# The first layer's shift and scale modulations computed by TensorE matmuls instead of VectorE passes

## What was changed

The 16 panels go to a free stretch of memory with a place for each, in a layout with the contraction on the partitions, and are loaded without waiting for one another. The two vectors are loaded as 16 columns, to which ScalarE applies silu. TensorE multiplies each panel in eight fp32 matmuls with two moving columns: two panels before the sums of squares, fourteen after. VectorE copies the 32 result columns out of PSUM. All projections and later modulations are as they were.

```diff
+    c_col, o = place("c_col", o, 2 * KT)
+    mod_w, o = place("mod_w", o, FIRST_MODS * D)          # FIRST_MODS = 2 * KT = 16
...
     @block.sync
-        sp.dma_start(silu_c[:, :], c_in.broadcast_to([P, 2 * D])).then_inc(c_loaded, 16)
-        for s in range(SLOTS):
-            sp.dma_start(col(raw, s, D), mod_panels[s, :, :]).then_inc(first_loaded[s], 16)
+        sp.dma_start(c_col[:, :], c_cols).then_inc(cols_loaded, 16)
+        def first_weights(start, end):
+            for n in range(start, end):
+                sp.dma_start(col(mod_w, n, D), first_mod[n, :, :]).then_inc(first_loaded[n], 16)
+        first_weights(0, 2)
         for dst, src in ((x, x_in), (ident, ident_in), (iota, iota_in), (mask, mask_in), (gfin, g_final),
                          (vec, vecs)):
             sp.dma_start(dst[:, :], src).then_inc(consts_loaded, 16)
-        with sp.Fori(1, NEXT_G) as i:
-            for s in range(SLOTS):
-                sp.wait_ge(first_used[s], i)
-                sp.dma_start(col(raw, s, D), mod_panels[i * SLOTS + s, :, :]).then_inc(first_loaded[s], 16)
-        for s in range(SLOTS):
-            sp.wait_ge(first_used[s], NEXT_G)
+        first_weights(2, FIRST_MODS)
...
     @block.tensor
+        def first_modulation(n):
+            pe.wait_ge(first_loaded[n], 16)
+            for kk in range(KT):
+                last = mm(bank[3][:, 2 * n:2 * n + 2], col(col(mod_w, n, D), kk, P), col(c_col, kk, 2),
+                          start=(kk == 0), stop=(kk == KT - 1))
+            last.then_inc(first_mods, 1)
+        pe.wait_ge(c_ready, 1)
+        first_modulation(0)
+        first_modulation(1)
         pe.wait_ge(ones_ready, 1)
         pe.wait_ge(consts_loaded, CONSTS * 16)
         for kk in range(KT):
             add_squares(1, kk, 2)
+        for n in range(2, FIRST_MODS):
+            first_modulation(n)
...
     ScalarE
-        act.wait_ge(c_loaded, 16)
-        nc.scalar.activation(silu_c[:, :], silu_c[:, :], ACT.Silu).then_inc(c_ready, 1)
+        act.wait_ge(cols_loaded, 16)
+        nc.scalar.activation(c_col[:, :], c_col[:, :], ACT.Silu).then_inc(c_ready, 1)
...
     VectorE
-        dve.wait_ge(c_ready, 1)
-        with dve.Fori(0, NEXT_G) as i:
-            for s in range(SLOTS):
-                dve.wait_ge(first_loaded[s], (i + 1) * 16)
-                modulation(V, col(raw, s, D), col(waste0, s, D), i * SLOTS + s, first_used[s])
-        for s in range(SLOTS):
-            dve.wait_ge(first_used[s], NEXT_G)
         dve.wait_ge(consts_loaded, CONSTS * 16)
+        dve.wait_ge(first_mods, FIRST_MODS)
+        order.step(V.tensor_copy(modv[:, 0:2 * FIRST_MODS], bank[3][:, 0:2 * FIRST_MODS]))
         carry(dve)
```

More of the change, by code:

```diff
@@ L74 @@
 MOD_G = OWN_G + NEXT_G
+FIRST_MODS = 2 * KT
 _groups = (("ccx", 2 * KT), ("cb", KT), ("qkvf", 4 * KT), ("gates", 3 * KT),
@@ L122, with build @@
 DFT = DFT_S + 2 * 2 * TS
-def build(nc, panels, closing, mod_panels, rows, x_in, c_in, vecs, g_final, k_cache, v_cache, bias_in, mask_in, dft_in,
+def build(nc, panels, closing, first_mod, mod_panels, rows, x_in, c_in, c_cols, vecs, g_final, k_cache, v_cache, bias_in, mask_in, dft_in,
           sub_keys, ident_in, iota_in, y_out, new_k, new_v):
@@ L165, in build @@
     u_lo, o = place("u_lo", o, KT * T, F32R)
+    bias_at = o
     bias, o = place("bias", o, 2 * 2 * TS)
@@ L180, in build @@
     mod_raw, _ = place("mod_raw", kc_at, 2 * D)
-    waste0, _ = place("waste0", gate2_at, SLOTS * D, BF16)
     branch, _ = place("branch", prob_at, SLOTS * T)
@@ L189, in build @@
     ms, o = place("ms", o, T)
-    rstd, _ = place("rstd", o, T)
+    rstd, o = place("rstd", o, T)
+    c_col, o = place("c_col", o, 2 * KT)
+    mod_w, o = place("mod_w", o, FIRST_MODS * D)
+    assert o <= bias_at
     act_t, o = place("act_t", arena, SEATS * TD)
@@ L244, in build @@
     consts_loaded = sem("consts_loaded")
-    first_loaded = [sem(f"first_loaded{s}") for s in range(SLOTS)]
-    first_used = [sem(f"first_used{s}") for s in range(SLOTS)]
+    first_loaded = [sem(f"first_loaded{n}") for n in range(FIRST_MODS)]
+    first_mods = sem("first_mods")
     mod_loaded = [sem(f"mod_loaded{b}") for b in range(2)]
@@ L250, in build @@
     c_loaded = sem("c_loaded")
+    cols_loaded = sem("cols_loaded")
     panel_loaded = [sem(f"panel_loaded{s}") for s in range(SLOTS)]
@@ L496, in _ @@
                     sp.wait_ge(mod_used[b], n * 2 + s // 2 + 1)
-                    sp.dma_start(col(mod_raw, b, D), mod_panels[(n + NEXT_G) * SLOTS + s, :, :]
+                    sp.dma_start(col(mod_raw, b, D), mod_panels[n * SLOTS + s, :, :]
                                  ).then_inc(mod_loaded[b], 16)
@@ L883, in _ @@
             shift_input(l, 0)
-            act.wait_ge(c_loaded, (l + 2) * 16)
+            act.wait_ge(c_loaded, (l + 1) * 16)
             nc.scalar.activation(silu_c[:, :], silu_c[:, :], ACT.Silu).then_inc(c_ready, 1)
@@ L1742 @@
     w_mod = a["w_mod"].reshape(DEPTH, D, N_MOD * KT, P).transpose(0, 2, 3, 1)
-    blocks = [w_mod[0, :2 * KT]]
+    blocks = []
     for l in range(DEPTH):
@@ L1803 @@
         "closing": np.concatenate(closing),
+        "first_mod": columns(a["w_mod"][0][:, :2 * D]),
         "mod_panels": mod_panels,
@@ L1807 @@
         "c_in": np.concatenate([a["c_ctx"], a["c"][0]])[None],
+        "c_cols": np.stack([a["c_ctx"], a["c"][0]]).reshape(2, KT, P).transpose(2, 1, 0).reshape(P, 2 * KT),
         "vecs": vecs,
```

## The program it belongs to

```python
mod_ctx = (silu(c_ctx) @ w_mod[l] + b_mod[l]).reshape(N_MOD, 1, 1, D_MODEL)    # N_MOD = 6, D_MODEL = 1024
mod_lat = (silu(c) @ w_mod[l] + b_mod[l]).reshape(-1, N_MOD, D_MODEL)
shift1, scale1, gate1, shift2, scale2, gate2 = mod
h = rmsnorm(x, g_mix) * (1 + scale1) + shift1
z = h @ w_in           # and so on: convolution, attention, Fourier mixer, PEER feed-forward
```

## The kernel as it stood

| | |
|---|---|
| time, median of 3 runs | 3239.12 us (3238.4 to 3239.33) |
| span of the profiled execution | 3237.2 us |
| mean granted TensorE clock | 0.979 of full |
| TensorE matmuls busy | 3049.3 us, 94% |
| VectorE busy | 2347.3 us, 73% |
| ScalarE / GpSimd busy | 33% / 39% |
| DMA, mean | 232 GB/s |

### One profiled run, no edit

The page is one execution under the profiler, slowest core; times in us unless marked ns, Lnnn a source line. Parts: engine busy times, 40 slices in busy tenths (PEclk is TensorE's granted clock), DMA queues, the critical chain, the costliest instruction groups (busy, mean ns, idle before and its releaser), DMA issues.

```text
span 3237.2 us, 59582 instructions
## 1 busy us (share of the span) xinstructions
PE 3049.3 (94%) x20002; PEld 2873.3 (89%) x20004; DVE 2347.3 (73%) x4241; ACT 1078.8 (33%) x1951; POOL 1248.7 (39%) x819
## 2 busy tenths in 40 slices
PE   3999989899899999999989999998999999999998
PEld 3999978799899999889979998797989999988897
DVE  6389563478988667998845985435899885689887
ACT  3323432335443222123333343223455332211232
POOL 0333321347950233444413332132588203344552
PEclk7999999999999999999989999998999999999999
DMA  5377621324573799999934774132347539999996
GB/s 225 130 241 256 214 74 59 111 91 156 200 300 127 266 366 363 365 361 418 380 133 164 251 255 145 49 115 81 114 160 279 213 126 346 363 355 370 382 414 258
DMA packets 163684, 750.62 MB, mean 232 GB/s; under 512 B 18032, under 2 KB 22512, under 8 KB 121584
## 3 DMA queue, kind: packets, MB, share of 16 engines
q1 hardware_dynamic: 119088, 467.98, 41.0%
q0 software_dynamic: 36864, 268.45, 21.4%
q10 hardware_dynamic: 7616, 12.85, 1.2%
HBM read 745.53 MB, written 3.67 MB: 231 GB/s over the span
## 4 chain that ended last, share of the span: by engine, by line
PE 75%; DVE 11%; issue 5%; ACT 3%; POOL 3%; DMA 1%; DVEq 1%; ACTq 0%; POOLq 0%; SPq 0%
PE bank L563 16%; PE bank L558 16%; PE bank L559 16%; PE bank L750 15%; POOL split_lo L405 2%; PE bank L769 2%; PE bank L770 2%; PE bank L766 2%; ACT split_hi L400 2%; PE bank L742 2%; DVE rowbuf L1587 2%; DVE split_lo L405 1%; DVE acc L1581 1%; PE bank L653 1%; DVE hot L1635 1%
## 5 line engine op out<-in xcount | busy, mean ns | idle before, releaser
L558 PE MATMUL bank<-h_hi,split_hi 128*128 128x256 f32 (+1 forms) x3712 | 1091.7, 315 | 68.0 <-DVE h_lo L1245 62.8
L559 PE MATMUL bank<-h_lo,split_hi 128*128 128x256 f32 (+1 forms) x3712 | 1065.6, 308 | 0.0
L405 POOL TENSOR_TENSOR split_lo<-raw,split_hi 128x1024 fp32r<-128x1024 f32 x254 | 670.0, 2641 | 971.8 <-ACT split_hi L400 970.3
L400 ACT ACTIVATE split_hi<-raw 128x1024 fp32r<-128x1024 f32 x512 | 542.9, 1061 | 1205.9 <-PE bank L563 967.8
L558 PEld LDWEIGHTS bank<-h_hi,split_hi 128*128 128x128 f32 x3712 | 710.4, 191 | 88.9 <-DVE h_lo L1245 79.3
L559 PEld LDWEIGHTS bank<-h_lo,split_hi 128*128 128x128 f32 x3712 | 711.4, 192 | 1.6
L405 DVE TENSOR_TENSOR split_lo<-raw,split_hi 128x1024 fp32r<-128x1024 f32 x258 | 320.5, 1242 | 454.3 <-ACT split_hi L400 453.7
L563 PE MATMUL bank<-h_hi,split_lo 128*128 128x256 f32 (+1 forms) x3712 | 616.3, 308 | 18.5 <-POOL split_lo L405 18.5
L750 PE MATMUL bank<-act_t,raw 128*128 (+1 forms) x2560 | 582.8, 381 | 0.0
L563 PEld LDWEIGHTS bank<-h_hi,split_lo 128*128 128x128 f32 x3712 | 559.6, 191 | 24.0 <-POOL split_lo L405 24.0
L750 PEld LDWEIGHTS bank<-act_t,raw 128*128 128x128 f32 x2560 | 475.8, 190 | 58.7
(11 more groups left out here) (185 smaller groups left out, 3383.4 us busy)
## 6 DMA issues: line engine op xcount, KB each, us to landing
raw<-panels SPq DMA_DIRECT2D x640, 512.0 KB, 3.7
mod_raw<-mod_panels SPq DMA_DIRECT2D x96, 512.0 KB, 4.3
act_t<-closing SPq DMA_DIRECT2D x32, 1024.0 KB, 8.9
raw<-closing SPq DMA_DIRECT2D x32, 1024.0 KB, 8.9
raw<-mod_panels SPq DMA_DIRECT2D x16, 512.0 KB, 5.4
bias<-bias_in ACTq DMA_DIRECT2D x16, 256.0 KB, 2.6
rowbuf<-rows,row_ring POOLq DMA_INDIRECT x256, 9.3
silu_c<-c_in SPq DMA_DIRECT2D x3, 1024.0 KB, 7.6
```

The costliest lines, as they stand in the source:

```text
L400: nc.scalar.activation(col(split_hi, s % 2, D), col(raw, slot, D), ACT.Copy).then_inc(hi_ready[s], 1)
L405: eng.tensor_tensor(col(split_lo, s % 2, D), col(raw, slot, D), col(split_hi, s % 2, D).bitcast(F32), ALU.subtract).then_inc(lo_ready[s], 1)
L558: mm(out, w_hi, rhs(rhs_hi, kk), start=(kk == 0), stop=False)
L559: mm(out, w_hi, rhs(rhs_lo, kk), start=False, stop=False)
```

## A guess before measuring

TensorE was taken to bound the layers, so the opening's shift reaches the end: modulations at 64 us instead of 44.4, 20 later, less 2.4 for the split, about 17 slower: 3256 us, between 3230 and 3268.

## Measured

The edit cost 0.51% of the run time.

The changed kernel takes 3257.48 us (median of 4 runs, 3254.29 to 3259.60); the kernel before took 3239.22 us in the same comparison. The ratio is 1.0051, with a 95% interval of 1.0037 to 1.0065, that is 12 to 21 us more. The profiled execution took 3254.29 us with a span of 3252.5 us; it is the fastest of the four.

What follows compares the result with a forecast made beforehand.

Steps and rivals of the forecast that it cites:

- The weight load sets the pace: In the 128 added fp32 matmuls, two records each: 0.11 us per load at full clock, 0.21 at 1.2 GHz.
- Such a stream does not hold the full clock: In the opening's modulation matmuls on TensorE: a stream that hardly moves columns was expected not to hold the full clock.
- The sum: Opening: squares end near 19 us, two panels add 4, twelve add 41: 64 us instead of 44.4.
- The saved wait for the split: After the reciprocal in the opening: VectorE need not idle 2.41 us, since layer 0's panels no longer wait for the modulations.
- A shift of the opening reaches the end undiminished: From the opening to the kernel's end: nothing later changes and TensorE bounds the layers, so the whole shift should arrive.
- The panels could arrive by about 30 us: Opening loads: streamed without the ring of four buffers, at 402 GB/s, panels and constants would be delivered by about 30 us.
- The strongest way to the other side: Opening: weight loads alone keep 2.4 GHz, 14 panels at 1.8 us end near 43 us, 3234 us; chance of faster 0.29.
- The warmer start of the projections: At TensorE's first projections: counted with the split toward 3234 us if weight loads keep 2.4 GHz; no separate size given.

## Review

### Why the prediction was right

The prediction was 3256 us and slower; measured were 3257.48 us. **The main cause** is that the fourteen panels behind the squares became 224 weight loads on TensorE, each with a matmul of two columns, of which 185 ran at 1.2 GHz, 0.213 us each, so that the stretch took 43.96 us. The modulations were complete at 64.44 us instead of the 44.37 us at which VectorE's 32 passes had ended.

- *The weight load sets the pace, because only two columns move: 0.11 us at the full clock, 0.21 at the half.* The prices were right: records started 0.112 us apart at the granted clock of 1.00 and 0.213 us at 0.50, so a panel of 16 took 1.8 or 3.4 us as predicted. The 0.21 had no working behind it; it was taken from a load of 0.34 us that lies where the trace has no record of the clock, and was called half clock though the column of its window shows 1.00. That the moving columns do not set the pace is shown: with 128 of them it was 0.112 us as well. With one matmul of eight left, TensorE waited for the later panels and the kernel took 3228.78 us. That the load and not the float32 matmul beside it is what takes the time was argued, not shown. A cost of every matmul alike is out: the float16 matmuls with 64 moving columns later in the changed kernel start 0.06 us apart. The Trainium skill, page "TensorE: Matmul & The Clock Gate", section "LDWEIGHTS (loading the stationary operand)", gives a load in ns as its columns divided by 1.2, which is 107 ns for 128 columns, and names no clock beside it. The trace's pace is near that at the full clock (0.112 us), not at the half clock (0.213 us).
- *Such a stream does not hold the full clock.* Right, and it was the step with the least behind it: the rows it rested on held no stream of so few columns. One of them was also misread. The 0.57 at 9.07 of 10 us busy is a mean over two levels; in that window the clock was 0.50 up to 68.5 us and 1.00 behind it. In the changed kernel the clock fell to 0.50 at 24.68 us and stayed there to the end of the stretch, though TensorE showed as busy 10.00 of 10 us. With 128 columns moving over the same loads, most of them zeros, the clock stayed at 1.00, the stretch took 25.17 us instead of 43.96, and the kernel took 3239.76 us, not to be told from the kernel before (0.9984 to 1.0003). The Trainium skill, page "TensorE: Matmul & The Clock Gate", section "What's actually happening", says that "the default state is throttled, and activity releases the throttle". The busy column does not tell which activity did so here: it was full in both stretches, one mostly at 1.2 GHz and one at 2.4.
- *The sum.* Predicted: squares done near 19 us, two panels at the full clock in 4 us, twelve at the half clock in 41 us, end at 64 us. Measured: the fourteen panels begin at 20.48 us, 39 records (2.4 panels) start at the full clock in 4.2 us, 185 at the half clock take 39.8 us, the end is 64.44 us. The start came 1.5 us later than predicted and the fourteen panels took 1.0 us less than the 45 predicted; that the two nearly cancel is luck.
- *The saved wait for the split, 2.4 us.* The wait did fall from 2.41 to 0.35 us, but the saving was 1.6 us: from the last product to the first scaled input it is now 6.82 us (64.44 to 71.26) instead of 8.44 (44.37 to 52.81). The copy out of PSUM is new, and the bias now starts 0.65 us after the last product instead of 0.53; `split_lo` on VectorE took 1.52 us instead of 1.22.
- *A shift of the opening reaches the end undiminished.* Right within the spread of the runs: the first projection came 18.45 us late, the median 18.26 us. In the profiled execution 15.3 us are left of it (span 3252.5 against 3237.2); that execution is the fastest of four which span 5.3 us. Where inside the layers those 3 us went was not traced.
- *The panels could arrive by about 30 us.* Somewhat early: with TensorE relieved, the last one was there by 33.59 us. ScalarE's queue loaded 1.7 MB more in the same stretch, about 4 us at 402 GB/s by estimate, which may be the difference.
- *The strongest way to the other side,* loads alone holding 2.4 GHz, gave 3234 us, 5 us under the kernel before, with the panels done near 43 us. The run with 128 columns shows that opening (42.98 us) at 3239.76 us, 1.8 us under the 3241.60 us of the kernel before beside it. The first projection came 3.0 us earlier: 1.4 from the panels and 1.6 from the split. The warmer start of the projections that the prediction counted on did not come: the clock was at 0.50 again when they began, behind 9.23 us in which TensorE waited.

That the loss came from the exchange of engines and not from the new loads was shown by putting the products back on VectorE with the new loads kept: 3240.39 us, ratio 0.9995 (0.9985 to 1.0004).

### What to carry to other kernels

And free loads first ask who else waits in the same queue: the panels streamed by 33.59 us, but constants placed ahead of the third panel cost VectorE the 2 us that the earlier projections saved.

### What the runs showed of the hardware

- Moving 128 columns per matmul instead of 2 made TensorE faster, 25.17 us instead of 43.96 for the same 224 loads, because the granted clock was 1.00 instead of 0.50. At the full clock two columns cost as much per record as 128, 0.112 us; at the half clock the two columns took 0.213 us.
- At the start of the kernel, 6.96 us of loads with two moving columns did not change the pace (0.213 us per record throughout). With 128 columns the pace went to 0.112 us at 9.94 us, where the trace's record of the clock begins at 1.00.
- The pace of the loads at the half clock was the same with the DMA at a share of 1.01 and at 0.01 (0.213 us per record in both): 400 GB/s into the same memory did not slow TensorE's reads.
